# The row offset of a PEER layer's best pairs: a step function in small instructions for a masked product and sum

**Profile.** One profiled execution on the slowest core, in us unless ns is written; L12 is line 12 of the kernel. 1 busy time (PEld: TensorE's weight loads), 2 busy tenths in 40 slices (PEclk: granted clock), 3 DMA queues, 4 the chain that ended last, 5 costly groups with the idle time before them and its releaser, 6 DMA issues. The chain is left out here.

```text
span 2015.8 us, 51489 instructions
## 1 busy us (share of the span) xinstructions
PE 1856.3 (92%) x19196; PEld 1615.6 (80%) x19196; DVE 1651.9 (82%) x3230; ACT 1250.9 (62%) x2553; POOL 427.4 (21%) x374
## 2 busy tenths in 40 slices
PE   5469998999999999999999878989999999999997
PEld 5356687888888888888777766778888888888886
DVE  8975788788898888799777977887888988887996
ACT  8635886565655555655576748865656555566554
POOL 6310774000000222133000006750000001221340
PEclk9559999999999999999999689999999999999999
DMA  2105455555565888799754043455655558887994
GB/s 82 44 25 163 126 159 163 181 173 179 174 203 170 289 297 300 261 331 332 255 171 146 12 178 116 156 165 182 178 172 181 191 185 273 301 302 257 326 338 153
DMA packets 107625, 397.68 MB, mean 197 GB/s; under 512 B 12849, under 2 KB 12849, under 8 KB 106993
## 3 DMA queue, kind: packets, MB, share of 16 engines
q1 hardware_dynamic: 88560, 319.84, 47.8%
q0 software_dynamic: 18944, 76.33, 12.2%
HBM read 389.92 MB, written 6.19 MB: 197 GB/s over the span
## 5 line engine op out<-in xcount | busy, mean ns | idle before, releaser
L229 ACT ACTIVATE wsp<-ring 128x512 f16<-128x512 f32 x1200 | 750.8, 629 | 638.0 <-PE ps L292 614.6
L290 PE MATMUL ps<-hs,wsp 128*128 128x256 f16 (+1 forms) x2672 | 739.5, 277 | 29.1 <-POOL wsp L240 14.1
L291 PE MATMUL ps<-hs,wsp 128*128 128x256 f16 (+1 forms) x2672 | 739.3, 277 | 0.0
L292 PE MATMUL ps<-hs,wsp 128*128 128x256 f16 (+1 forms) x2672 | 739.3, 277 | 0.0
L290 PE MATMUL ps<-hT,wsp 128*128 128x256 f16 x2048 | 558.5, 273 | 6.3 <-DVE hT L1807 6.3
L292 PE MATMUL ps<-hT,wsp 128*128 128x256 f16 x2048 | 558.5, 273 | 0.0
L291 PE MATMUL ps<-hT,wsp 128*128 128x256 f16 x2048 | 558.5, 273 | 0.0
L242 DVE SCALAR_TENSOR_TENSOR wsp<-ring,wsp 128x512 f16<-128x512 f32 x624 | 416.9, 689 | 152.8 <-ACT wsp L229 150.9
L249 DVE SCALAR_TENSOR_TENSOR wsp<-ring,wsp 128x1024 f16<-128x1024 f32 x216 | 264.2, 1224 | 103.2 <-ACT wsp L229 98.7
L290 PEld LDWEIGHTS ps<-hs,wsp 128*128 128x128 f16 x2672 | 261.8, 98 | 74.8 <-POOL wsp L240 12.1
L292 PEld LDWEIGHTS ps<-hs,wsp 128*128 128x128 f16 x2672 | 261.9, 98 | 39.7
(11 more groups left out here) (324 smaller groups left out, 1952.9 us busy)
## 6 DMA issues: line engine op xcount, KB each, us to landing
ring<-in_v SPq DMA_DIRECT2D x256, 512.0 KB, 4.7
ring<-in_ub SPq DMA_DIRECT2D x216, 512.0 KB, 3.5
ring<-in_ua SPq DMA_DIRECT2D x40, 512.0 KB, 3.5
ring<-in_wq SPq DMA_DIRECT2D x32, 512.0 KB, 3.5
ring<-in_win SPq DMA_DIRECT2D x32, 512.0 KB, 3.5
ring<-in_glu SPq DMA_DIRECT2D x16, 512.0 KB, 3.9
big<-in_hgs POOLq DMA_DIRECT2D x1, 4096.0 KB, 14.0
ring<-in_wout SPq DMA_DIRECT2D x8, 512.0 KB, 4.0
```

Of the source, the lines that this page charges most:

```text
L229: nc.scalar.activation(wsp[:, k % 2, 0, cols], ring[:, k, cols], ACT.Copy, scale=scale).then_inc(hi_ready, 1)
L290: nc.tensor.matmul(out, w_hi, hi, start=start, stop=False, **kw)
L291: nc.tensor.matmul(out, w_hi, lo, start=False, stop=False, **kw)
L292: return nc.tensor.matmul(out, w_lo, hi, start=False, stop=stop, **kw)
```

**Timings so far.**

- time, median of 3 runs (lowest, highest): 2015.84 us (2015.21, 2018.8)
- span of the profiled execution: 2015.8 us
- TensorE matmul, busy: 1856.3 us (92%)
- VectorE, busy: 1651.9 us (82%)
- ScalarE, busy: 1250.9 us (62%)
- GpSimd, busy: 427.4 us (21%)
- L240, GpSimd's split of half a block in `ua` and `wq`, x144: min / median / max: 1.142 / 1.157 / 3.277 us

**Computes.**

```python
v1, i1 = lax.top_k(s1, PEER_TOPK)
v2, i2 = lax.top_k(s2, PEER_TOPK)
cand = (v1[..., :, None] + v2[..., None, :]).reshape(T, PEER_HEADS, PEER_TOPK * PEER_TOPK)
cidx = (i1[..., :, None] * PEER_NKEYS + i2[..., None, :]).reshape(T, PEER_HEADS, PEER_TOPK * PEER_TOPK)
sc, pos = lax.top_k(cand, PEER_TOPK)
idx = jnp.take_along_axis(cidx, pos, axis=-1).reshape(T, PEER_HEADS * PEER_TOPK)
gate = jax.nn.softmax(sc, axis=-1).reshape(T, PEER_HEADS * PEER_TOPK).astype(x.dtype)
...
act = jax.nn.gelu(jnp.einsum('tkd,td->tk', u_tab[ii], xi), approximate=False) * gi
return jnp.einsum('tk,tkd->td', act, v_tab[ii])
```

**Change tried.** For the prompt's lists the row offset is no longer the sum over 16 ranks of mask times step. The position is copied to 16-bit floats (`at`), and the offset, a step function of the position, is put together from comparisons with constants and multiply-adds on 128x256 values. The sample's lists keep the old way. The mask `past` is still made, as the key of the row is still picked by it.

```diff
+RECT_AT = [b for b in itertools.accumulate(c for _, r, c in RECTS for _ in range(r))]
...
+                self.at = halves(self.n)
...
+        def peer_row_start_dve(v, cnt, r):
+            vv = nc.vector
+            ts, stt = vv.tensor_scalar, vv.scalar_tensor_tensor
+            parts = [r.picked[2][:, k * r.n:(k + 1) * r.n] for k in range(5)]
+            at, one, two, fives, threes, units = (r.at, *parts)
+
+            def past(a, start, other):
+                return stt(out=a, in0=at, scalar=float(start), in1=other, op0=ALU.is_ge, op1=ALU.add)
+            cnt.add(ts(one, at, float(RECT_AT[0]), float(RECTS[0][2]), ALU.is_ge, ALU.mult))
+            cnt.add(ts(two, at, float(RECT_AT[1]), float(RECTS[1][2]), ALU.is_ge, ALU.mult))
+            cnt.add(ts(fives, at, float(RECT_AT[2]), None, ALU.is_ge))
+            cnt.add(ts(threes, at, float(RECT_AT[4]), None, ALU.is_ge))
+            cnt.link(ts(units, at, float(RECT_AT[7]), 0.0, ALU.subtract, ALU.max))
+            cnt.add(vv.tensor_tensor(one, one, two, ALU.add))
+            cnt.add(past(fives, RECT_AT[3], fives))
+            cnt.link(past(threes, RECT_AT[5], threes))
+            cnt.add(vv.tensor_tensor(units, units, one, ALU.add))
+            cnt.link(past(threes, RECT_AT[6], threes))
+            cnt.add(stt(out=units, in0=fives, scalar=float(RECTS[2][2]), in1=units, op0=ALU.mult, op1=ALU.add))
+            cnt.link(past(threes, RECT_AT[7], threes))
+            cnt.link(stt(out=r.row_start, in0=threes, scalar=float(RECTS[3][2]), in1=units, op0=ALU.mult, op1=ALU.add))
+
         def peer_first_dve(v, cnt, r):
...
+            if r is main:
+                cnt.add(vv.tensor_copy(r.at, pos))
             L_(vv.tensor_copy(r.pos2, pos[:, :, None].to_broadcast([P, n, 2])))
             L_(vv.tensor_tensor(ranks2(r, ranks(r, r.past)), r.pos2[:, :, None, :].to_broadcast(pair),
                                 ranks2(r, starts[:, None, :].to_broadcast([P, n, TK])), ALU.is_ge))
+            if r is main:
+                peer_row_start_dve(v, cnt, r)
+                L_(vv.tensor_tensor(heads(r, r.picked[1]), heads(r, r.past),
+                                    r.key_steps[:, :, None, :].to_broadcast(byhead), ALU.mult))
+                return
             cnt.add(vv.tensor_tensor(ranks(r, r.picked[0]), ranks(r, r.past), steps[:, None, :].to_broadcast([P, n, TK]),
                                      ALU.mult))
```

**Outcome.** Slower: a run takes 0.74% more time than it did.

| | before | after |
|---|---|---|
| time, median of 4 runs (lowest, highest) | 2017.32 us (2015.21, 2019.1) | 2031.06 us (2028.23, 2033.16) |
| ratio, 95% interval | | 1.0074 [1.0059, 1.0089] |
| span of the profiled execution | 2015.8 us | 2028.5 us |
| TensorE matmul, busy | 1856.3 us | 1859.7 us |
| VectorE, busy | 1651.9 us | 1663.9 us |

The kernel became slower, by 0.74% in the ratio and by 13.7 us between the two medians.

A forecast was written before the change was run, and what follows sets the result against it. TensorE, 92% busy, bounds the kernel, with waits for VectorE; per layer 7.55 us removed and 8.6 us added end VectorE about 1 us later, 2 us in all: 2017.8 us, range 2014.0 to 2023.5.

The forecast's parts named there:

- What sets the time at this place: End of the first 20 blocks of each PEER layer: TensorE waits for VectorE; earlier end returns at most 1.6 us.
- The own time of the small instructions: Copy and thirteen operations on 256 elements, per PEER layer: 0.3 us each without waiting, 4.2 us in all.
- The price of meeting GpSimd: A small VectorE operation meeting a GpSimd instruction takes about 0.8 us more: 1.25 us against 0.42 us.
- the number of those waits: Five or six waits of 0.8 us per layer, one for each of five linked groups or a little more.
- The strongest way to end slower: All fourteen wait: 17.5 us per layer, 2036 us; half that loss, 2026 us, likelier; slower by over 0.2%: 0.30.
- GpSimd gains little: GpSimd's splitting beside the changed part: the small operations hold it up about as long as the product did.

**Why the prediction was wrong.**

The main cause: the thirteen small instructions and the copy run while GpSimd splits weights, and nearly each of them waits for the GpSimd instruction under way. One takes 1.1 to 1.4 us in place of 0.2 to 0.4. So thirteen took 14.69 us where the product and the sum that they replace took 7.55 us, and VectorE's chain, for which TensorE's transposes wait, ended 5.5 to 5.8 us later in each of two layers. Run a second time when GpSimd was idle, the same thirteen took 3.69 us; in their old place they took 4.52 us with GpSimd held off, and 9.33 us with each split cut into two instructions.

Point by point:

- What sets the time at this place: the forecast said that TensorE's transposes wait for VectorE, that an earlier end could bring back 1.6 us at most, and that a later end is lost in full. The lateness did reach the time: the transposes' wait rose from 0.4 and 0.5 us to 10.4 us a layer. What an earlier end would bring was not measured: no run ended VectorE's chain earlier than before without holding GpSimd back. Of those 10.4 us, only 5.5 to 5.8 are time lost by VectorE's end; most of the rest is TensorE arriving sooner, by 4.2 us in layer 0.
- The own time of the small instructions, estimated at 0.3 us each, was right: 3.69 us for thirteen, 0.28 us each, once GpSimd was idle.
- The price of meeting GpSimd, 0.8 us, was a little low: 1.19 us less 0.22 us is about 0.97 us for a scalar operation, 0.85 us for a two-input one (1.15 less 0.29, 1.27 less 0.43).
- **The step that failed is the number of those waits.** The forecast took five or six for the fourteen, because five additions in a row had taken only 2.29 us, and so put the added instructions at 8.6 us a layer. Thirteen of the fourteen waited: the copy at 1.24 us and twelve of the thirteen. With the copy they took 15.9 us (1.17 and 14.69); about 12 of these are waiting, if each has 0.28 us of its own, where the forecast put 4.4. The 2.29 us of the five additions were read as five operations on 256 elements at 0.46 us, but a merged row shows the shape of its first alone, and a mean hides who waited. One at a time, in VectorE's timeline of the kernel before:

```profile
274.53 0.42 DVE L1393 TENSOR_TENSOR big<-big 128x256 f32<-128x256 f32 x1
274.86 0.28 DVE L1393 TENSOR_TENSOR big<-big 128x128 f32<-128x128 f32 x1
275.06 0.32 DVE L1393 TENSOR_TENSOR big<-big 128x160 f32<-128x160 f32 x1
275.30 0.35 DVE L1393 TENSOR_TENSOR big<-big 128x192 f32<-128x192 f32 x1
275.57 1.25 DVE L1393 TENSOR_TENSOR big<-big 128x128 f32<-128x128 f32 x1
```

  And GpSimd's at that place:

```profile
267.25 6.73 POOL L240 TENSOR_TENSOR wsp<-ring,wsp 128x512 f16<-128x512 f32 x6
275.38 4.69 POOL L240 TENSOR_TENSOR wsp<-ring,wsp 128x512 f16<-128x512 f32 x4 [1.40 <-ACT wsp L229]
```

  GpSimd stood idle, waiting for ScalarE, from 273.98 to 275.38 us. Four additions began in that time and took 0.28 to 0.42 us; the fifth began beside a split and took 1.25 us, on 128 elements. So the one that met GpSimd paid in full, and the row says nothing of how often a meeting is escaped. In the stage of the change GpSimd has work queued all the time (14.40 us busy in the 14.69 us of the thirteen), and then nearly each VectorE instruction meets a split, whether or not it waits for the one before it.
- The strongest way to end slower had been named as just this, all fourteen waiting, 17.5 us a layer and 2036 us; it was given little weight. The fourteen took 15.9 us, 8.3 more than what they replace. Neighbours gave a part back: the conversion of the position behind the added copy (0.41 us for 1.38), the subtraction L1476 (0.69 us for 1.54) and, in layer 0, the addition ahead of the copy (0.81 us for 1.43) waited less for GpSimd this time, or not at all.
- That GpSimd gains little was wrong, though it cost nothing by itself: beside the thirteen its splits start 1.11 to 1.48 us apart, where in the kernel before, beside the product and its two 4096-wide neighbours with two inputs, they took 3.20 us each; and it was done before VectorE's last three 4096-wide operations. TensorE was therefore through earlier, and stood idle longer.
- Not forecast at all was the clock: after the 10.4 us of idleness TensorE ran at 1.2 GHz for about 4 us (granted clock 0.50 from 334 to 338 us, 1.00 from 338 to 340), and the stretch behind VectorE's last step took 1.4 us longer in each layer.

The Trainium skill, "SBUF — State Buffer", section "SBUF: two separate sides", says that VectorE and GpSimd share a pair of ports under an exclusive lock, taken for a whole instruction by the engine that starts first, and that it concerns VectorE instructions with two SBUF inputs or in a two-port mode. The trace agrees for VectorE's waits: an operation of 0.22 us lasts 1.19 us beside splits of 1.16 us and 0.71 us beside splits of 0.67 us; and the sums (one input) took 4.41 to 4.42 us with GpSimd at work and without. It agrees for GpSimd's waits behind the long two-input operations: in the kernel before, the splits beside the product and its neighbours lasted 3.20 us in place of 1.16. It does not show GpSimd held up by the short scalar operations: beside these the splits start every 1.11 to 1.12 us, as they do with no such operation about.

**What to carry to other kernels.**

Before a long VectorE instruction is cut into many short ones, look at what GpSimd does in that stage: while it streams elementwise instructions, a short scalar or two-input operation of VectorE costs about one GpSimd instruction (here 1.1 to 1.4 us), on 128 elements as on 256, so it is the number of such instructions that counts. Not every kind pays this: the searches for the best (`MAX8`, 0.22 us) and the sums took the same time beside splits and without. A rate taken from another stretch holds only if the neighbour was as busy there: read the other engine's timeline beside the row, and take a merged row apart before its mean is used. Where two engines end a stage nearly together, a change that helps one at the other's expense, as holding GpSimd or halving its splits did, moves a part of the wait rather than removing it: of 13.7 us, 9.1 and 7.3 came back.

**What the runs showed of the hardware.**

- A VectorE instruction that contends with a stream of splits gets its turn about once for each split, even among the five that VectorE issues with no wait between them. Beside splits of 0.67 us these five start every 0.63 us, beside splits of 1.16 us every 1.11 us. In the 14.69 us of all thirteen, twelve splits started; the one VectorE instruction that did not wait began right behind its neighbour, at 311.13 us, before the next split at 311.21.
- A scalar operation on 128x256 16-bit values takes 0.22 us and starts 0.14 us after the last one when GpSimd is idle; a two-input one with scalar takes 0.42 us.
- GpSimd's side depends on the operation. Its splits start every 1.11 to 1.12 us beside the scalar operations, as alone; every 1.30 to 1.48 us beside most of the short two-input operations with a scalar; and beside the two-input 4096-wide operations one takes up to 3.2 us. So in 11.2 us of the kernel before, from 299.0 to 310.2 us, with three of the long ones, only six splits ran.
